# Attention heads of a two-block kernel: projections by token tile in two banks, probability turns three steps behind the scores, output projection inside the last pair

**Profile.** The page is one execution under the profiler, slowest core; times in us unless marked ns, Lnnn a source line. Parts: engine busy times, 40 slices in busy tenths (PEclk is TensorE's granted clock), DMA queues, the critical chain, the costliest instruction groups (busy, mean ns, idle before and its releaser), DMA issues.

```text
span 2313.2 us, 27522 instructions
## 1 busy us (share of the span) xinstructions
PE 2217.2 (96%) x9790; PEld 1757.7 (76%) x9790; DVE 1304.0 (56%) x2136; ACT 751.4 (32%) x967; POOL 121.6 (5%) x148
## 2 busy tenths in 40 slices
PE   7999999999999999999899999899999978887999
PEld 5887888888888888887688888678777756665887
DVE  5667768576677767677632332532278764445333
ACT  5232323232232324233331221622244443443111
POOL 0000000000000000000000000000004002110000
PEclk9999999999999999999999999899999987888999
DMA  6555555555465554555463444333323220101332
GB/s 203 180 157 154 152 165 153 159 160 159 130 183 152 156 168 152 154 159 166 132 210 100 132 132 136 121 91 91 94 69 98 80 74 32 37 0 56 136 118 91
DMA packets 213848, 294.33 MB, mean 127 GB/s; under 512 B 16074, under 2 KB 150114, under 8 KB 212642
## 3 DMA queue, kind: packets, MB, share of 16 engines
q1 hardware_dynamic: 200722, 256.12, 35.9%
q0 software_dynamic: 8624, 29.04, 4.6%
q10 hardware_dynamic: 4448, 8.45, 1.0%
HBM read 273.51 MB, written 20.05 MB: 127 GB/s over the span
## 4 chain that ended last, share of the span: by engine, by line
PE 92%; DVE 3%; ACT 2%; issue 1%; POOL 1%; DMA 0%; ACTq 0%; DVEq 0%; POOLq 0%
PE ps L2096 27%; PE ps L2098 27%; PE ps L2097 27%; PE ps L2179 2%; PE ps L2419 1%; PE ps L2183 1%; PE ps L2400 1%; PE ps L2186 1%; PE ps L2398 1%; PE ps L2193 1%; PE ps L2168 1%; PE ps L2342 1%; PE ps L2401 0%; PE ps L2410 0%; DVE w_lo L1586 0%
## 5 line engine op out<-in xcount | busy, mean ns | idle before, releaser
L2096 PE MATMUL ps<-hn_hi,w_hi 128*128 128x512 f32 x1280 | 522.2, 408 | 0.8 <-DVE hn_lo L1338 0.8
L1586 DVE TENSOR_TENSOR w_lo<-w_raw,w_hi 128x1024 fp32r<-128x1024 f32 x174 | 216.1, 1244 | 523.8 <-ACT w_hi L1025 522.4
L2098 PE MATMUL ps<-hn_hi,w_lo 128*128 128x512 f32 x1280 | 505.6, 395 | 0.0
L2097 PE MATMUL ps<-hn_lo,w_hi 128*128 128x512 f32 x1280 | 505.3, 395 | 0.0
L1025 ACT ACTIVATE w_hi<-w_raw 128x1024 fp32r<-128x1024 f32 x174 | 184.2, 1059 | 532.7 <-PE ps L2098 489.9
L1328 DVE TENSOR_TENSOR w_lo<-w_raw,w_hi 128x1024 fp32r<-128x1024 f32 x162 | 198.1, 1223 | 247.3 <-ACT w_hi L900 246.5
L2096 PE MATMUL ps<-w_hi,y_hi 128*128 128x512 f32 x768 | 308.2, 401 | 10.4 <-DVE y_lo L1595 7.5
L900 ACT ACTIVATE w_hi<-w_raw 128x1024 fp32r<-128x1024 f32 x162 | 171.3, 1058 | 426.2 <-PE ps L2098 417.3
L2097 PE MATMUL ps<-w_lo,y_hi 128*128 128x512 f32 x768 | 306.4, 399 | 0.0
L2098 PE MATMUL ps<-w_hi,y_lo 128*128 128x512 f32 x768 | 306.3, 399 | 0.0
L2096 PEld LDWEIGHTS ps<-hn_hi,w_hi 128*128 128x128 f32 x1280 | 240.2, 188 | 62.0 <-issue 7.7
(11 more groups left out here) (349 smaller groups left out, 2367.4 us busy)
## 6 DMA issues: line engine op xcount, KB each, us to landing
ada_raw<-in_w_ada_dram SPq DMA_DIRECT2D x128, 384.0 KB, 3.4
w_raw<-in_ssm_w_in_dram SPq DMA_DIRECT2D x96, 512.0 KB, 4.3
w_raw<-in_ssm_w_in_dram SPq DMA_DIRECT2D x128, 256.0 KB, 3.8
w_raw<-in_w_in_dram SPq DMA_DIRECT2D x64, 512.0 KB, 3.9
w_raw<-in_ssm_w_out_dram SPq DMA_DIRECT2D x60, 512.0 KB, 3.9
csb<-cs_rows POOLq DMA_DIRECT2D x32, 512.0 KB, 5.9
w_raw<-in_w_out_dram SPq DMA_DIRECT2D x32, 512.0 KB, 5.4
y_rows<-yt POOLq DMA_DIRECT2D x8, 1024.0 KB, 8.1
```

The source lines that it names most:

```text
L1586: nc.vector.tensor_tensor(w_lo[:, slot, :], w_raw[:, slot, :], w_hi[:, slot, :].bitcast(F32), ALU.subtract).then_inc(lo_ready, 1)
L2096: nc.tensor.matmul(out_, a_hi, b_hi, start=start, stop=False)
L2097: nc.tensor.matmul(out_, a_hi, b_lo, start=False, stop=False)
L2098: return nc.tensor.matmul(out_, a_lo, b_hi, start=False, stop=stop)
```

**Starting point.**

| | us |
|---|---|
| median of 3 runs (lowest, highest) | 2314.54 (2313.51, 2315.24) |
| the profiled execution | 2314.7 |
| its span in the trace | 2313.2 |
| PE busy | 2217.2 (96%) |
| DVE, ACT, POOL busy | 1304.0, 751.4, 121.6 |

**Task.**

```python
q = (rms_norm(q_comp, q_a_norm) @ w_uq).reshape(B, S, 8, 128 + 64)
kv = (rms_norm(kv_comp, kv_a_norm) @ w_ukv).reshape(B, S, 8, 128 + 128)
q_nope = rms_norm(q_nope, q_norm_nope); k_nope = rms_norm(k_nope, k_norm_nope)
q_pe = apply_rope(rms_norm(q_pe, q_norm_rope), cos, sin)      # k_pe likewise, one for all heads
s = (q_nope @ k_nope.T + q_pe @ k_pe.T) * sm_scale            # causal mask, softmax to p
y_att = (p @ v) * silu(ga)
x = x + gate * (concat(y_rnn, y_att) @ w_out)
```

**Patch.** On every engine `pair` is replaced, and the loop over pairs is written out.

PE. The projection of a pair is eight tiles: `tile(g, t)`, t 0 to 3 for q and 4 to 7 for k and v, each over the whole depth of 512 (12 products) into one bank; from the second pair on banks 0 and 1 in turn, each tile waiting for ACT to have read the tile two before. Pair 0 uses all eight banks. The order of a pair is now spread over all steps:

```diff
+            def scores(p):
+                g = p + 1
+                cur = g < PAIRS
+                for k in range(8):
+                    if cur and 1 <= k <= 5:
+                        tile(g, k + 2)
+                    score(p, k)
+                    if not cur:
+                        out2_tiles((1, 2, 2, 2, 2, 2, 1, 1)[k])
+                    if k >= 3:
+                        turn_prob(p, k - 3)
+                head_sum(p, 0)
+                turn_prob(p, 5)
                 if cur:
+                    turn_q_tok(g)
+                else:
+                    out2_tiles(1)
+                turn_prob(p, 6)
+                if g + 1 < PAIRS:
+                    tile(g + 1, 0)
+                elif not cur:
+                    out2_tiles(2)
+                turn_prob(p, 7)
+                head_sum(p, 1)
+                if cur:
+                    turn_rest(g)
+            def turn_rest(g):
+                if g + 1 < PAIRS:
+                    tile(g + 1, 1)
+                turn_k_tok(g)
+                if g + 1 < PAIRS:
+                    tile(g + 1, 2)
+                turn_qpe(g)
+            for t in range(8):
+                tile(0, t)
+            turn_kpe()
+            turn_q_tok(0)
+            tile(1, 0)
+            pe.wait_ge(kpt_ready, 1)
+            pe.wait_ge(mask_ready, 1)
+            turn_rest(0)
+            for p in range(PAIRS):
+                scores(p)
```

ACT reads each tile by itself, once as it is and once squared (`read_tile`: `q_tok` and `q_sq`, `kv_tok` and `k_sq`). q isn't scaled any more: the exponential takes the query's reciprocal norm as its scale (`nrs`), and the row maximum is multiplied by it:

```diff
+                    nc.scalar.activation(prob[qb][:], ps[:, score_bank(p, k), 0:n], ACT.Exp,
+                                         bias=sm[:, 1, k:k + 1], scale=nrs[:, qb, h:h + 1],
+                                         accum_out=sm[:, 2, k:k + 1]).then_inc(exp_ready, 1)
```

After step 7 ACT takes the square root of the norms, copies out qt, reads tiles 0 and 1 of the next pair, copies kt, reads tile 2 and copies qpt (`turned`). DVE's order after the last step:

```diff
+                scale_prob(p, 7)
+                keep_prob(p, 5)
+                head_out(p, 0)
+                keep_prob(p, 6)
                 if cur:
+                    norms(g)
+                keep_prob(p, 7)
+                if cur:
+                    scale_k(g)
+                    scale_qpe(g)
+                    pair_lo(g * 4 + 7)
...
+                head_out(p, 1)
```

```diff
-            panels(3, U_GA, 1, 4)
+            panels(3, U_GA, 2, 4)
             turn_kr()
             sum_latents()
-            panels(3, U_GA, 4, 4, first=1)
+            panels(3, U_GA, 4, 4, first=2)
```

More of the change, by code:

```diff
@@ L102 @@
 LRU_STEPS = 18
-PAIR_STEPS = 21
 ROUND = 1.5 * 2 ** 23
@@ L1196, in _ @@
                 split_hi(U_GA + u, u, landed_before(U_GA) + 1)
-            panels(3, U_GA, 4, ga, 4)
+            panels(3, U_GA, 3, ga, 4)
+            act.wait_ge(root_asked, 3)
+            nc.scalar.activation(small[:, 12:24], small[:, 12:24], ACT.Sqrt).then_inc(root_done, 1)
+            panels(3, U_GA, 4, ga, 4, first=3)
             act.wait_ge(rnn_done, RNN_BLOCKS)
@@ L1253, in _, with read_tile @@
[L1253 to L1266, removed]
+            def read_tile(g, t):
+                bank = tile_bank(g, t)
+                if t % 4 < 3:
+                    act.wait_ge(tile_done, g * 6 + t - t // 4 + 1)
+                else:
+                    act.wait_ge(unit_used, U_PAIR + g * 4 + t // 4 * 2 + 2)
+                if t < 4:
+                    if g and t == 0:
+                        act.wait_ge(q_turned, g)
+                        act.wait_ge(rope_turned, g)
+                    acc = ps[:, bank, 0:2 * QH]
+                    nc.scalar.activation(q_tok[:, t, :, :].rearrange("p h n -> p (h n)"), acc, ACT.Copy,
+                                         scale=rsq[:, t:t + 1])
+                    nc.scalar.activation(q_sq[:, t, :, :].rearrange("p h n -> p (h n)"), acc, ACT.Square,
+                                         scale=rsq[:, t:t + 1]).then_inc(tile_read, 1)
+                else:
+                    r = rskv[:, t - 4:t - 3]
+                    nc.scalar.activation(kv_tok[g % 2][:, t - 4, :, :].rearrange("p h n -> p (h n)"),
+                                         ps[:, bank, :], ACT.Copy, scale=r)
+                    keys = ps[:, bank, :].rearrange("p (h n) -> p h n", h=2)[:, :, 0:NOPE]
+                    nc.scalar.activation(k_sq[:, t - 4, :, :], keys, ACT.Square, scale=r).then_inc(tile_read, 1)
@@ new lines, in _, with out2_panel @@
+            for t in range(4):
+                read_tile(0, t)
+            for n in range(4, 6):
+                pair_hi(n)
+            for t in range(4, 8):
+                read_tile(0, t)
+            for n in range(6, 8):
+                pair_hi(n)
+            turned(0)
+            for p in range(PAIRS):
+                scores(p)
+            pair_hi(PAIRS * 4 + 7)
+            for b in range(KB - 2, KB):
+                make_y2_hi(b)
+            def out2_panel(i, last, first=0):
+                for u in range(first, OUT2_UPP):
@@ L2027, in _, with out2_panel @@
-            dve.wait_ge(y2_lo_ready, KB)
+            q_sums(0)
+            for n in range(4, 6):
+                pair_lo(n)
+            k_sums(0)
+            for n in range(6, 8):
+                pair_lo(n)
+            norms(0)
+            scale_k(0)
+            scale_qpe(0)
+            for p in range(PAIRS):
+                scores(p)
+            dve.sem_inc(z_bank_freed, NT)
+            for b in range(KB - 2, KB):
+                make_y2_lo(b)
             dve.sem_inc(out_stored, 16)
-            def out2_panel(i, last):
-                for u in range(OUT2_UPP):
+            def out2_panel(i, last, first=0):
+                for u in range(first, OUT2_UPP):
@@ L2399, in score @@
+                nc.tensor.matmul(ps[:, bank, 0:n], qt[:, h, at], kt[:, h, 0:n], start=True, stop=False)
                 rows = slice(h * ROPE, (h + 1) * ROPE)
-                nc.tensor.matmul(out_, qpt[rows, at], kpt[rows, 0:n], start=False, stop=False)
-                nc.tensor.matmul(ps[:, 4 + k % 2, qb * P:n], ident[:], maskn[:], start=False, stop=True
+                nc.tensor.matmul(ps[:, bank, 0:n], qpt[rows, at], kpt[rows, 0:n], start=False, stop=False)
+                nc.tensor.matmul(ps[:, bank, qb * P:n], ident[:], maskn[:], start=False, stop=True
@@ L2476, in _, with out2_unit @@
-            pair(PAIRS, True, False)
-            with pe.Fori(0, OUT_PANELS) as i:
+            turn_rest(0)
+            for p in range(PAIRS):
+                scores(p)
+            def out2_unit(i, u):
+                pe.wait_ge(y2_lo_ready, (u + 1) * TKT)
+                tok_unit(i * OUT2_UPP + (U_OUT2 + u + 1), u % RING, TCOL,
+                         [lambda b: y2_block(b, 0), lambda b: y2_block(b, 1)], u * TKT,
+                         u == 0, u == OUT2_UPP - 1,
+                         lambda t: pe.wait_ge(z_bank_freed, i * NT + t + 1), z_bank_done)
```

554 lines of the change are left out of this document (312 added, 242 removed).

**Outcome.** Run time went down by 3.0%.

The changed kernel takes 2242.87 us (median of 4 runs, 2240.51 to 2244.95) against 2314.03 for the kernel before on the same chip: a ratio of 0.9695, 95% interval 0.9678 to 0.9711. Predicted were 2244.5 (2236 to 2268). The profiled execution takes 2244.95, its span is 2243.4, 69.8 less than before.

The account below looks back on a forecast made before the run. PE was taken as the bound, busy 96% of the span, but short of clock and idle a fifth of the time around the heads. Terms summed to 73.4 us, less 3.5 for the clock: 2244.5 us, range 2236 to 2268.

Parts of the forecast that it names:

- GA panels and start, to score 0: Before the first pair's score 0: panels gain 3.6 us net; start 15.75, plus 2.08 for q tiles done ahead, 17.8.
- p = 0 and 1: First two head pairs: 45.7 us each after the change, 114.9 - 91.4, a gain of 23.5 us.
- p = 2: Third head pair, without a next pair's tiles: 41.0 us against 55.0, gain 14.0, with a stall of 2.0.
- p = 3: Last head pair, filled with sixteen out2 tiles: 20.9 us net of them against 33.9, a gain of 13.0.
- out2 begins warm: Start of the output projection after the last pair: PE at full clock there gains 1.5 us.
- clock taken back: 3.5 us taken off the summed gain, since the third pair's stall of 2.0 is near those before clock falls.
- One panel later POOL has long been done: 4.7 gained: GA panels: moving the latents' sums one panel later saves PE's 1.59 us wait and 3.1 lost to clock.
- The pairs' walk: Queues followed step by step through a steady pair: 45.7 us, with PE stalls of 0.85 and 1.35.
- Rival A: Head pairs: the clock goes on falling once a pair, 21 us more, 2266 us; chance 0.14.
- Rival B: Head pairs: DVE or ACT is late at each step, 28 us more, 2273 us; chance 0.10.
- C: Whole stage: two banks in turn leave gaps at every tile and the clock swings; 2348 us, slower; chance 0.05.
- D: Parts around the heads give nothing, only 3.6 us and a part of the start; 2255 us; chance 0.08.

Follow-up runs that it names:

- lag2_one_bank: The changed kernel, but probabilities are turned two steps behind the score, not three, and always in one bank; 2242.95 us, 0.9701 of the kernel before.
- bunched_lag2_one_bank: The changed kernel, but tiles 3 to 7 stand before score 0 and turns run two steps behind in one bank; 2257.01 us, 0.9755 of the kernel before.
- two_deep_bunched: The changed kernel with two score banks, two probability buffers, one turn bank, lag of two, and tiles 3 to 7 before score 0; 2255.98 us.
- steps_as_before: The changed kernel with tiles and weight splits placed nearly as before the change, two score banks and probability buffers, one turn bank, lag of two; 2265.86 us.

**Why the prediction was right, by its own steps.**

| term | predicted | measured |
|---|---|---|
| GA panels and start, to score 0 | 3.6 + 15.75 | 1924.55 - 1908.06 = 16.5 |
| p = 0 and 1 | 23.5 | 114.9 - 88.8 = 26.1 |
| p = 2 | 14.0 | 55.0 - 41.8 = 13.1 |
| p = 3 | 13.0 | 33.95 - (43.5 - 22.4) = 12.9 |
| out2 begins warm | 1.5 | (1.00 - 0.60) x 3.7 = 1.5 |
| clock taken back | -3.5 | in the rows above |

The measured terms make 70.1, the spans differ by 69.8. The mechanism was right: PE became the bound of the pairs, with 42.3 of 44.4 us busy at full clock, and the waits left are those named, at 0.86 (0.85 was said), 1.19 (1.35), 1.55 and 0.94 in p = 2 (2.0 in one) and 3.90 (3.2) at the start. The start, the second largest term, rests on the two traces alone, for no run puts the old start back: from 1869.8 to score 0 PE waited 12.6, 6.7 and 2.2 us before, and 1.36, 3.90 and 1.19 after. That the total came out within 2 us is luck in part: the terms held 3.3 us too much, and the 3.5 taken back for the clock cancelled them. These steps were off:

- **The sum counted 2.08 twice.** Three q tiles done at score 0 instead of half the depth is work moved to the front, and no time gained there: the 41.0 us of p = 2 already had three tiles left out. Without it the terms made 71.3.
- **"One panel later POOL has long been done: 4.7 gained"** failed: 0.9. The step priced PE's wait and clock and not what else was late. DVE, slowed by POOL, brings the next gates 27.95 us after the first in any case; before, PE's own delay of 7.4 us hid that. With the sums' own 2.5 us in the next panel and 1.0 for the rotary key's work before the last one (1.1 was said), the GA panels gave nothing.
- **The start's first wait** was put at tile 4, for the second latent. It came at tile 0, 1.36: a tile goes over the whole depth, so it needs all four low blocks of its latent where half a depth needed two.
- **The pairs' walk** came to 45.7 us and the pair takes 44.4. Stalls were 2.05 and not 2.2. The products were 42.3 and not 43.4, mostly by a misreading: turning q and k was put at 3.3 us "at full clock", but in the earlier trace rows these transposes start 0.21 us apart at a granted clock of 0.50. At full clock eight of them take 0.87 and the other eight 0.79 (the row below the list). Against these 1.6 us too much stand tiles of 2.18 and 2.88 us where 2.08 and 2.8 were said. This makes the gain of p = 0 and 1 26.1 and not 23.5.
- **The clock**, for which 3.5 was taken back, lost 0.04 x 41.8 = 1.7 us in p = 2, behind its two waits, and nothing in the other pairs.

PE's timeline, the eight transposes of q in the second pair of the changed kernel:

```profile
1982.96 1.04 PE L2590 MATMUL ps<-ident,q_tok 128*128 128x128 f32 x8
```

The text's reason for the gain, "the wait for the one turn bank has gone", was too narrow. The second bank is worth nothing by itself (lag2_one_bank); the wait was the end of a chain that began with a weight split in front of the copy on DVE.

Rival A (clock falls once a pair) came in p = 2 alone. In the experiments the fall comes back behind waits of 2.3 to 2.7 us, but also behind 1.94 (bunched_lag2_one_bank) and 1.35 (first pair of two_deep_bunched), and not behind 1.36 in the second. Rival B needed waits at each step, of which there is none. C: at 1.00 of the clock with two banks in turn in 88.8 us of pairs, nothing of it is there, and PE's timeline has no idle time where a tile changes the bank. The section "A second HAM failure mode: psum-queue depth-cycling" of the Trainium skill's "TensorE: Matmul & The Clock Gate" does not describe this kernel. D was right for the 3.6 us of the GA panels and wrong for the start, which gave 16.5.

**What to carry to other kernels.**

Where a wait is long, follow the waiting engine's queue to its head: here a weight split that could only start after the last tile stood before the copy and maximum that PE needed, and with buffers two deep such a place costs 5.8 us a pair, with deeper ones 1.4. Cover and depth replace each other, so try the cheaper before paying for both, and keep the depth for what the cover can't reach. A stage that has nothing of its own for cover takes it from the next stage: sixteen tiles of the output projection between the last scores gave 12.4 us, and before a removed stall is counted, the other engines must be asked when they would have been ready.

**What the runs showed of the hardware.**

- Beside GpSimd's squares and additions VectorE is slower: a scaling of 128x512 took 1.77 us instead of 0.43, five products 6.99 instead of 3.60, and 3.60 when GpSimd did less. The Trainium skill gives a cause in "SBUF — State Buffer", "Who interferes with whom": the two engines take one pair of ports in turn, for a whole instruction. The durations agree with it, though no row shows who held a port. On a path it cost 2.8 us in one panel.
- The same wait of 2.7 us was followed by a pair at 0.87 of the clock in one place and 0.97 in the next of the same kernel (steps_as_before); the same waits of up to 1.4 us by 0.87 and 1.00 (two_deep_bunched, 52.2 and 46.4 us).
- Transposes of 128x128 start 0.21 us apart at a granted clock of 0.50 and 0.11 apart at 1.00, so a row's cost must be read together with its clock.
- Profiled executions differ by up to 6.5 us at the start of the heads, with the same code before it.
